# Expert layers of a two-layer decoder step: 200 tokens dense in full f32 from the landing ring, 64 tokens through gathered expert rows

## The chip, the cores and the metric

One core of one Trainium2 chip runs the whole step. The metric is device microseconds of that core, the median of repeated executions. Lower is better.

## The reference, cut to what matters

Two layers. Layer 0 is an mLSTM mixer, layer 1 a windowed attention; each is followed by a post-norm, a product-key expert layer (PEER) and another post-norm. There are 264 tokens (256 of a prompt, 8 samples), a model width D of 1024, and per expert layer 16,384 experts of which each token uses 8 heads x 16 = 128.

```
q = (xt @ w_q).reshape(T, 8, 2, 128)
sc = einsum('thpc,hpnc->thpn', q, subkeys)            # 128 scores per half
top_s, top_i = top_k(sc, 16)                          # then the best 16 of the 16 x 16 sums
gate = softmax(best_s); idx = 128 * i + j             # 128 experts per token
a = gelu(einsum('td,ted->te', x, u[idx]))
out = einsum('te,ted->td', a * gate, v[idx])
x = LayerNorm(ALPHA * x + out)
```

All inputs and outputs are f32. U and V of a layer are 64 MB each, so reading both whole is 128 units of 512 KB each, twice.

## The kernel before, in words

**Units and the ring.** Weights come in units of 512 KB (128 partitions x 1024 f32) through a ring of four slots, `raw`. SyncE issues one DMA for each unit as soon as its slot is released (line 424). The table `PHASES` says who releases: "pe" means the last matmul of the unit, "pool" and "dve" mean the engine that makes the low half.

**Three products.** Most weight stages split f32 in two rounded halves. ScalarE casts the high half (line 1008), GpSimd (line 1911) or VectorE (line 1422) subtracts to get the low half, into the four half-unit buffers of `split`. TensorE then makes high*high, high*low and low*high. The weight's halves of a projection or of U meet the activations' halves `xh` and `xl`; the halves of V meet `wsplit`, the halves of the coefficients (ScalarE line 1122, VectorE line 1599). Every matmul goes through a helper whose line is 434, so the rows of the profile carry L434 nearly everywhere; tiles and shapes tell them apart. Where an operand is plain f32, the profile shows two MATMUL instructions for one `mm` of the program.

**One expert layer, all in `peer(L)` of each engine.**

1. Sixteen units make the queries `pq` (264 columns). Eight small filler products (four `mm`) follow.
2. Scores: sixteen `mm` for the 8 samples at once (64 rows, token x head), then two tiles of 128 tokens with sixteen `mm` each. VectorE chooses: top 16 of each half, the 16 x 16 sums, the top 16 of those, and the indices (`choose`, lines 1430 to 1474), once for the samples and once for each tile.
3. Meanwhile TensorE does the 128 units of U for 256 tokens (`u_unit`: 24 matmuls of 256 columns; ScalarE applies Gelu, line 1071, and fills one row of ones, line 1087). Two PSUM banks take turns.
4. At unit 60 the choices are turned with transposes (lines 582 and 583). From unit 64 on, one gate set of 8 tokens is spread in every two units (`gate_set`, 8 `mm` of one-hot tables of 128 x 128 that VectorE writes, lines 1543 and 1548), and VectorE multiplies the gates into the matrix `w3` of 128 rows x 256 tokens (`apply`, line 1556), then the Gelu rows of units 64 on (`take_row`, line 1563). There are 32 sets.
5. The 128 units of V (`y_unit`: 12 matmuls of 512 columns). The output is token by d, in four banks. During this stage the 8 samples are done: 8 indirect DMAs fetch their 128 rows of U each (line 1972), 8 DMAs repeat a token's x over the partitions (line 1979), VectorE makes the dot products (line 1630), 8 more indirect DMAs fetch V rows (line 1983), and TensorE makes the sums (16 `mm` with a 32-column stationary side, then 8 `mm` to turn them).
6. The four banks are copied (lines 1153 and 1643), turned with 16 transposes (line 668), added to the residual (line 1384), and the norm sums them with a matrix of ones.

Of the kernel before, what the change touches and what calls it, by code (L numbers as in the profile page):

```python
# [13 lines left out]
P = 128  # L29
# [58 lines left out]
def n_split(n):  # L88
    return _before(n, "pool", "dve")
# [19 lines left out]
for _n, _c in (("ident", P), ("iota", P), ("ones", P), ("head_of", PH), ("token_of", NSM), ("fold_y", NSM)):  # L109
    CONSTS[_n] = (_at, _c)  # L110
    _at += _c
NCONST = _at
SETS = TP // 8
ROWS_S = PH * NSM


EXP_AT = 56
TURN_AT = 60
SPREAD_AT = 64
assert SPREAD_AT + 2 * SETS == NK and all(n % RING == 0 for n in (EXP_AT, TURN_AT, SPREAD_AT, NK))  # L120


DOTS_AT = 56
COEF_AT = 76
YS_AT = 100
YS_TURN_AT = 108
assert all(n % RING == 0 for n in (DOTS_AT, COEF_AT, YS_AT, YS_TURN_AT))
# [3 lines left out]
TILES = [(0, P), (P, P)]  # L131
# [7 lines left out]
def _build(nc, io, ctx):  # L139
# [41 lines left out]
    wsplit = rounded("wsplit", "scb", [P, 4, 2, TP])  # L181
    xh_f, xl_f, split_f, wsplit_f = (v[:].bitcast(F32) for v in (xh, xl, split, wsplit))
# [43 lines left out]
    turned = top[:, 0:3 * TP].rearrange("p (k t) -> p k t", k=3)  # L226
    gelu = top[:, 3 * TP:(3 + RING) * TP].rearrange("p (k t) -> p k t", k=RING)
# [96 lines left out]
    n_w3 = NK * TP  # L324
    w3 = big[:, 0:n_w3].rearrange("p (i t) -> p i t", t=TP)
    skeys = big[:, (NK - 5 * PH) * T:(NK - 5 * PH) * T + 2 * PH * NK].rearrange("p (h n) -> p h n", n=NK)
    pq = big[:, (NK - 4 * PH) * T:(NK - 2 * PH) * T].rearrange("p (h t) -> p h t", t=T)


    q_pad = big[:, SPREAD_AT * TP:SPREAD_AT * TP + 2 * PH * ROWS_S]  # L330
    carve = carver(big[:, n_w3:])
    top_s_s = carve(2, TOPK)
    top_iu_s = carve(2, TOPK, dt=U32)
    best_u_s = carve(1, TOPK, dt=U32)
    rank_f_s = carve(1, TOPK)
# [12 lines left out]


    x_t = big[:, n_w3 - 17 * NSM * DC:n_w3 - 16 * NSM * DC].rearrange("p (t c) -> p t c", c=DC)  # L350
    x_all = big[:, 0:2 * D].rearrange("p (s d) -> p s d", d=D)
    u_rows = big[:, 2048:2048 + NSM * D].rearrange("p (t d) -> p t d", d=D)
    v_rows = big[:, 10240:10240 + NSM * D].rearrange("p (t d) -> p t d", d=D)
    y_s = big[:, 2048:2048 + D]
    y_t = scb[:, 2048:4096].rearrange("p (a d) -> p a d", d=D)
    U_ROWS_FREE = (2048 + NSM * D) // TP
    V_ROWS_FREE = (10240 + NSM * D) // TP
    turned_bank = [pb[:, 0, :], pb[:, 1, :], pa[:, 0, :], pa[:, 2, :]]
    scores = scb.rearrange("p (a h n) -> p a h n", a=2, n=NK)
    score_of = [scores[:, 0], scores[:, 1]]  # L360
    hot = scb.rearrange("p (s k t n) -> p s k t n", s=2, k=2, t=8)

# [4 lines left out]
    low_done = {k: sem(f"low_done_{k}") for k in ("pool", "dve")}  # L367
# [8 lines left out]
    def turned_at(i):  # L376

        if i % 2 == 0:
            return pb[:, 0, :].rearrange("p (e s q) -> p e s q", e=4, s=1)
        return pb[:, 0:2, :].rearrange("p b (e s q) -> p (b e) s q", e=2, s=2)  # L380

# [46 lines left out]
    def _(pe):  # L428
# [115 lines left out]
        def peer(L):  # L544
# [7 lines left out]
            low0 = 2 * _before(base, "pool")  # L552
# [12 lines left out]
            last.then_inc(sem("scores_done"), 1)  # L565
            for a, (t0, n) in enumerate(TILES):
                if a:
                    pe.wait_ge(sem("scores_copied"), 2 * L + a)
# [3 lines left out]
                u_unit(0, a)  # L572
            u_unit(0, 2)
            u_unit(0, 3)
            with pe.Fori(1, TURN_AT // RING) as it:
                for k in range(RING):
                    u_unit(it, k)
# [1611 lines left out]
```

## Time and profile before

| | us |
|---|---|
| runs of the kernel (3) | 2251.63, 2252.30, 2252.32; median 2252.3 |
| span of the profiled execution, first to last instruction | 2251.2 |
| TensorE busy in it | 2210.3 (98%) |
| VectorE, ScalarE, GpSimd busy | 1489.0, 1130.5, 967.8 |
| layer 0: scores and U, to the first matmul of V | 465.8 to 898.5 |
| layer 0: V, to the first sum of the norm | 898.5 to 1255.2 |

Each profile row names line, engine, operation, the tile written and those read, and the shape. Durations of matmuls include the drain of the pipeline (about 0.28 us for a lone matmul of 128 or 256 columns), so the rate of a run of matmuls is read from starts, or from the length of the run less one drain, not from the mean. The profile gives no time of its execution beside the span; the span is 1.1 us under the median of the runs.

### The profile page before, as it was taken

To read this page: it belongs to the slowest core of one execution; us is meant where nothing else is said; L and a number is where in the kernel's file an instruction comes from. 1 tells how busy PE (TensorE), PEld (TensorE's weight loads), DVE (VectorE), ACT (ScalarE), POOL (GpSimd) and SP (SyncE) were. 2 spreads that over 40 slices of the span, in tenths; PEclk is the share of its full clock that TensorE was granted. 3 is DMA by queue.
4 is the path that set the end of the run, shared out by engine and by line. 5 is a ranking of instruction groups with operands and counts; after the bars stand their busy time and mean duration, and the time that the engine had idled before them with its cause. 6 is when DMAs were issued, how large, how long until landed. Compare 5 with 4: busy or idle time off the path is not lost.

```text
span 2251.2 us, 45116 instructions
## 1 busy us (share of the span) xinstructions
PE 2210.3 (98%) x14308; PEld 1938.0 (86%) x14308; DVE 1489.0 (66%) x3200; ACT 1130.5 (50%) x2251; POOL 967.8 (43%) x810
## 2 busy tenths in 40 slices
PE   9999999999999999999999989999999999999997
PEld 8955557899999999888878778999999998888876
DVE  6335554269739999666756653299289997667656
ACT  6633341456654434555555442466644445555554
POOL 7801111579986766010100542699877661012000
PEclk9999999999999999999999989999999999999999
DMA  6548997445554444667855624455544445578652
GB/s 258 182 183 357 359 362 286 155 141 188 185 168 144 137 148 140 191 213 277 315 180 187 188 90 131 142 186 187 177 150 140 140 142 175 194 284 282 237 171 101
DMA packets 113796, 443.03 MB, mean 197 GB/s; under 512 B 14813, under 2 KB 15557, under 8 KB 104249
## 3 DMA queue, kind: packets, MB, share of 16 engines
q1 hardware_dynamic: 92712, 335.38, 44.1%
q0 software_dynamic: 18640, 105.52, 12.4%
q10 hardware_dynamic: 2368, 1.15, 0.2%
q8 instruction: 45, 0.74, 0.1%
q14 instruction: 31, 0.25, 0.0%
HBM read 400.40 MB, written 41.57 MB: 196 GB/s over the span
## 4 chain that ended last, share of the span: by engine, by line
PE 93%; DVE 3%; ACT 2%; issue 2%; POOL 1%; ACTq 0%; POOLq 0%; DVEq 0%
PE pa L434 80%; PE pb L434 12%; POOL split L1911 1%; DVE big L1717 0%; ACT big L1320 0%; DVE big L1402 0%; DVE top L1400 0%; ACT split L1008 0%; DVE xl L1414 0%; POOL split L1919 0%; DVE halves L1717 0%; DVE big L1836 0%; DVE big L1832 0%; PE pb L748 0%; ACT big L1039 0%
## 5 line engine op out<-in xcount | busy, mean ns | idle before, releaser
L1008 ACT CAST split<-raw 128x512 fp32r<-128x512 f32 x1176 | 723.7, 622 | 856.5 <-PE pa L434 788.5
L434 PE MATMUL pa<-xh,split 128*128 128x256 f32 (+1 forms) x5280 | 962.0, 283 | 3.9 <-POOL split L1911 1.6
L1911 POOL TENSOR_TENSOR split<-raw,split 128x512 fp32r<-128x512 f32 x640 | 831.0, 1307 | 248.5 <-ACT split L1008 206.5
L434 PEld LDWEIGHTS pa<-xh,split 128*128 128x128 f32 x5280 | 816.0, 188 | 7.8 <-issue 5.5
L434 PE MATMUL pa<-xl,split 128*128 128x256 f32 (+1 forms) x2640 | 743.1, 281 | 2.4 <-DVE xl L1414 2.1
L434 PE MATMUL pa<-split,wsplit 128*128 128x512 f32 x3072 | 697.9, 389 | 0.0
L434 PEld LDWEIGHTS pa<-split,wsplit 128*128 128x128 f32 x3072 | 576.1, 188 | 121.2 <-issue 1.7
L1422 DVE TENSOR_TENSOR split<-raw,split 128x512 fp32r<-128x512 f32 x512 | 353.1, 692 | 246.9 <-ACT split L1008 246.9
L434 PEld LDWEIGHTS pa<-xl,split 128*128 128x128 f32 x2640 | 497.8, 189 | 5.7 <-DVE xl L1414 5.6
L1548 DVE TENSOR_SCALAR scb<-pa,top 128x128 f32<-128x128 f32 x512 | 168.3, 397 | 0.0
L1563 DVE TENSOR_TENSOR big<-big,top 128x256 f32 (+1 forms) x128 | 139.3, 1088 | 36.0 <-ACT top L1071 23.1
L434 PE MATMUL pa<-big,raw 128*128 128x264 f32 x640 | 151.5, 394 | 0.8 <-DVE big L1853 0.5
L434 PEld LDWEIGHTS pa<-big,raw 128*128 128x128 f32 x640 | 121.2, 192 | 27.5 <-issue 6.3
L434 PE MATMUL pb<-scb 128*128 128x128 f32 (+2 forms) x1056 | 133.8, 278 | 0.0
L434 PEld LDWEIGHTS pb<-scb 128*128 128x128 f32 (+1 forms) x1056 | 124.1, 191 | 3.2 <-issue 3.1
L1972 POOL DMA_INDIRECT big<-in_u_rows,big x16 | 16.8, 1047 | 226.9 <-DVE wsplit L1599 222.6
L1599 DVE TENSOR_TENSOR wsplit<-big,wsplit 128x256 fp32r<-128x256 f32 x256 | 107.2, 419 | 0.0
L1919 POOL TENSOR_TENSOR split<-raw,split 128x512 fp32r<-128x512 f32 x24 | 33.6, 1427 | 165.1 <-DVE big L1384 154.8
L1122 ACT CAST wsplit<-big 128x256 fp32r (+1 forms) x256 | 102.4, 401 | 0.0
L434 PE MATMUL pb<-big 128*128 128x128 f32 (+5 forms) x454 | 88.4, 410 | 2.3 <-DVE big L1646 1.2
L1556 DVE TENSOR_TENSOR big<-big,pb 128x1024 f32 (+1 forms) x64 | 77.2, 1206 | 9.7 <-PE pb L434 9.4
L434 PEld LDWEIGHTS pb<-big 128*128 128x128 f32 (+3 forms) x454 | 56.3, 180 | 29.7 <-issue 21.6
(285 smaller groups left out, 1551.9 us busy)
## 6 DMA issues: line engine op xcount, KB each, us to landing
raw<-in_units SPq DMA_DIRECT2D x636, 512.0 KB, 3.3
big<-in_state_in POOLq DMA_DIRECT2D x20, 1024.0 KB, 9.2
out_state_out<-big POOLq DMA_DIRECT2D x20, 1024.0 KB, 9.3
halves<-in_state_in POOLq DMA_DIRECT2D x12, 1024.0 KB, 8.8
out_state_out<-halves POOLq DMA_DIRECT2D x12, 1024.0 KB, 11.6
big<-x_rows POOLq DMA_DIRECT2D x16, 512.0 KB, 6.5
out_c_prompt<-big POOLq DMA_DIRECT2D x4, 1024.0 KB, 7.3
big<-in_skeys POOLq DMA_DIRECT2D x2, 1024.0 KB, 7.6
```

What stands on the lines that cost most here:

```text
L434: return pe.matmul(out, lhs, rhs, start=start, stop=stop)
L1008: nc.scalar.copy(split[:, 2 * (n % 2) + half, 0, :], ring[:, slot, half * 512:(half + 1) * 512]).then_inc(high_done, 1)
L1122: nc.scalar.copy(wsplit[:, i % 4, 0, :], big[:, bass.ds(it * (4 * TP) + i * TP, TP)] if it is not None else w3[:, i, :]).then_inc(sem("w_h ...
L1422: V.tensor_tensor(split[:, 2 * (n % 2) + half, 1, :], ring[:, slot, o], split_f[:, 2 * (n % 2) + half, 0, :], ALU.subtract).then_inc(low_d ...
L1548: last = V.tensor_scalar(hot[:, s % 2, 0, t, :], iota_p, i_col, g_col, ALU.is_equal, ALU.mult)
L1556: V.tensor_tensor(w, w, g, ALU.mult).then_inc(sem("gates_applied"), 1)
L1563: V.tensor_tensor(w, w, gelu[:, i % RING, :], ALU.mult).then_inc(sem("row_gated"), 1)
L1599: V.tensor_tensor(wsplit[:, i % 4, 1, :], big[:, bass.ds(it * (4 * TP) + i * TP, TP)], wsplit_f[:, i % 4, 0, :], ALU.subtract).then_inc(se ...
L1911: nc.gpsimd.tensor_tensor(split[:, v, 1, :], ring[:, (a + k) % RING, o], split_f[:, v, 0, :], ALU.subtract).then_inc(low_done["pool"], 1)
L1919: nc.gpsimd.tensor_tensor(split[:, v, 1, :], ring[:, u % RING, o], split_f[:, v, 0, :], ALU.subtract).then_inc(low_done["pool"], 1)
L1972: pool.indirect_dma_start(u_rows[:, t, :], None, io["u_rows"], bass.IndirectOffsetOnAxis(ap=pick_u[:, t:t + 1], axis=0)).then_inc(sem("u_g ...
```

## The change

- 200 of the 264 tokens stay dense (TD = 200); the other 64 (56 of the prompt and the 8 samples) go through gathered rows, in four groups of 16 tokens. A group has 128 rows: 8 heads x 16 tokens, one expert of each head for each token per step, hence 16 steps for each group, 64 for U and 64 for V.
- The dense part multiplies full f32: the stationary side is read straight from the ring slot, the moving side is `x` or a row of `w3` with 200 columns. The casts and subtractions of U and V are gone; TensorE itself releases the slots. `x` is completed after the norm by ScalarE (`x_whole`).
- V is multiplied the other way round, so its result is d by token and needs no transposes; the output copies are gone.
- 25 gate sets instead of 32, from unit 78 on. The turn of the choices is at unit 72, the exponentials at 68.
- x of each group is spread over the partitions by 8 `mm` (`spread_x`), with a copy before (`repeat_x`) and behind (`keep_x`) on ScalarE.
- U step: GpSimd issues the indirect DMA and multiplies the buffer of three steps earlier with x (128x1024); ScalarE adds it up (`add_dot`, placed behind the Gelu of unit i where pace(k + LEAD) + 5 <= i). V step: indirect DMA, and VectorE multiplies by the coefficient and adds (128x1024). Gathers are paced by `pace` against the units that TensorE has used, into 8 buffers. After each group 8 `mm` of 16 columns fold the 8 heads together (`fold`), and VectorE adds the result to x.

```diff
-PHASES = [("pool", U_IN, U_QKV), ("pe", U_QKV, U_PQ[0]), ("pool", U_PQ[0], U_V[0]), ("dve", U_V[0], U_KV),
-          ("pool", U_KV, U_BO), ("pe", U_BO, U_PQ[1]), ("pool", U_PQ[1], U_V[1]),
-          ("dve", U_V[1], N_UNITS)]
+PHASES = [("pool", U_IN, U_QKV), ("pe", U_QKV, U_PQ[0]), ("pool", U_PQ[0], U_U[0]), ("pe", U_U[0], U_KV),
+          ("pool", U_KV, U_BO), ("pe", U_BO, U_PQ[1]), ("pool", U_PQ[1], U_U[1]), ("pe", U_U[1], N_UNITS)]
...
+GS = 4
+TS = 16 * GS
+TD = T - TS
+SETS = TD // 8
+STEPS = TOPK * GS
+BUFFERS = 8
+LEAD = 3
+FIRST_LOOP = 8
+EXP_AT = 68
+TURN_AT = 72
+SPREAD_AT = NK - 2 * SETS
+PQ_ROW = 86
+GATED_AT = 76
+FOLD_AT = [168, 196, 224, 255]
+PACE = [(16, 0), (SPREAD_AT, 36), (NK, STEPS), (248, 2 * STEPS)]
...
             def u_unit(it, i):
+                pe.wait_ge(landed[i % RING], it * 16 + 16 * ((base + i) // RING + 1))
                 pe.wait_ge(evacuated, it * RING + (g0 + i - 1))
-                x_tile(pa[:, i % 2, 0:TP], "pool", it * (2 * RING) + (low0 + 2 * i + 2), n_split(base) + i, n=TP)
-
-            pe.wait_ge(sem("q_padded"), L + 1)
-            for p in range(2):
-                for h in range(PH):
-                    last = mm(scores_s[:, p, :], q_pad[:, (2 * h + p) * ROWS_S:(2 * h + p + 1) * ROWS_S],
-                              skeys[:, 2 * h + p, :], h == 0, h == PH - 1)
-            last.then_inc(sem("scores_done"), 1)
...
+            def gathered_scores():
+                pe.wait_ge(sem("q_padded"), L + 1)
+                for n in range(2 * GS):
+                    for hh in range(2):
+                        for h4 in range(4):
+                            hp = 2 * (4 * hh + h4) + n % 2
+                            last = mm(pb[32 * h4:32 * h4 + 32, n // 4, (n % 4) * NK:(n % 4 + 1) * NK],
+                                      q_pad[:, n // 2, hp, :], skeys[:, hp, :], hh == 0, hh == 1)
+                last.then_inc(sem("scores_done"), 1)
+            def tile_scores(a):
...
+            def spread_x(g):
+                if g < 2:
+                    pe.wait_ge(sem("scores_copied"), 3 * L + 3)
+                else:
+                    pe.wait_ge(sem("x_spread_kept"), GS * L + g - 1)
+                pe.wait_ge(sem("x_repeated"), GS * L + g + 1)
+                for c in range(DC):
+                    last = mm(pb[:, 2 * (g % 2) + c // 4, (c % 4) * P:(c % 4 + 1) * P],
+                              x_rep[g][:, c * P:(c + 1) * P], ident)
+                last.then_inc(sem("x_spread"), 1)
+            gathered_scores()
...
+            def v_unit(it, i, first=False, last=False):
+                pe.wait_ge(landed[i % RING], it * 16 + 16 * ((base + i) // RING + 1))
+                row = w3[:, i, :] if isinstance(it, int) else big[:, bass.ds(it * (RING * TD) + i * TD, TD)]
+                for c in range(DC):
+                    if first and c in (4, 6):
+                        pe.wait_ge(evacuated, group[0] - 1 + (c - 4) // 2)
+                    ins = pe.matmul(y_bank(c), ring[:, i % RING, c * P:(c + 1) * P], row,
+                                    start=first and c % 2 == 0, stop=last, skip_group_check=True)
+                    if last and c in (1, 3, 5):
+                        ins.then_inc(sem("y_done"), 1)
+                ins.then_inc(units_used, 1)
+            def v_units(a, b):
...
+            def fold(g):
+                pe.wait_ge(sem("y_ready"), GS * L + g + 1)
+                if g >= 2:
+                    pe.wait_ge(sem("y_folded_in"), GS * L + g - 1)
+                for c in range(DC):
+                    last = mm(pb[:, g % 2, c * 16:(c + 1) * 16], y_sum[g % 2][:, c * P:(c + 1) * P], cst("fold16"))
+                last.then_inc(sem("y_folded"), 1)
 
...
+            def add_dot(k):
+                act.wait_ge(sem("row_times_x"), STEPS * L + k + 1)
+                b = row_bufs[k % BUFFERS]
+                nc.scalar.activation(b, b, ACT.Identity, accum_out=dots[:, k:k + 1]).then_inc(sem("dot_done"), 1)
+                if k % TOPK == TOPK - 1:
+                    o = slice(k - TOPK + 1, k + 1)
+                    act.wait_ge(sem("dot_done"), STEPS * L + k + 1)
+                    nc.scalar.activation(dots_g[:, o], dots[:, o], ACT.Gelu).then_inc(sem("dots_gelu"), 1)
...
+                u_row(i)
+                while k < STEPS and pace(k + LEAD) + 5 <= i:
+                    add_dot(k)
+                    k += 1
...
+            for s in range(SETS):
+                apply(s)
+                if s + 2 < SETS:
+                    hot_j(s + 2)
                 if s:
-                    dve.wait_ge(sem("row_gated"), n_r + 2)
-                apply(0, s)
-                if s == 0:
...
+                for k in range(TOPK):
+                    q = STEPS + TOPK * g + k
+                    if k == TOPK // 2 and g:
+                        add_folded(g - 1)
+                    dve.wait_ge(row_landed[q % BUFFERS], rows_in(L, q))
+                    row, by = row_bufs[q % BUFFERS], coef[:, q - STEPS:q - STEPS + 1]
+                    if k == 0:
+                        ins = V.tensor_scalar(y, row, by, None, ALU.mult)
+                    else:
+                        dve.wait_ge(sem("row_added"), STEPS * L + q - STEPS)
+                        ins = V.scalar_tensor_tensor(y, row, by, y, ALU.mult, ALU.add)
+                    ins.then_inc(sem("row_added"), 1)
+                dve.wait_ge(sem("row_added"), STEPS * L + TOPK * (g + 1))
+                V.engine_nop().then_inc(sem("y_ready"), 1)
+            add_folded(GS - 1)
...
+            for q in range(2 * STEPS + LEAD):
+                if q < 2 * STEPS:
+                    if BUFFERS <= q < STEPS + BUFFERS:
+                        pool.wait_ge(sem("dot_done"), STEPS * L + q - BUFFERS + 1)
+                    elif q >= STEPS + BUFFERS:
+                        pool.wait_ge(sem("row_added"), STEPS * L + q - STEPS - BUFFERS + 1)
+                    pool.wait_ge(units_used, u0 + pace(q))
+                    table, pick, k = (io["u_rows"], pick_u, q) if q < STEPS else (v_table, pick_v, q - STEPS)
+                    pool.indirect_dma_start(row_bufs[q % BUFFERS], None, table, bass.IndirectOffsetOnAxis(
+                        ap=pick[:, k:k + 1], axis=0)).then_inc(row_landed[q % BUFFERS], 16)
+                k = q - LEAD
+                if 0 <= k < STEPS:
+                    if k % TOPK == 0:
+                        pool.wait_ge(sem("x_spread_kept"), GS * L + k // TOPK + 1)
+                    pool.wait_ge(row_landed[k % BUFFERS], rows_in(L, k))
+                    b = row_bufs[k % BUFFERS]
+                    nc.gpsimd.tensor_tensor(b, b, x_sp[k // TOPK], ALU.mult).then_inc(sem("row_times_x"), 1)
 
```

## Rows read from the trace of the kernel before

**Rows 1.** The page: busy time, share of the span and instructions of each engine.

```profile
PE 2210.3 (98%) x14308; PEld 1938.0 (86%) x14308; DVE 1489.0 (66%) x3200; ACT 1130.5 (50%) x2251; POOL 967.8 (43%) x810
```

**Rows 2.** Busy by stretch of layer 0; last columns: clock, DMA share, GB/s.

```profile
465.80:898.50 432.70, 432.30 (x3691) 431.78 (x3691) 362.06 (x891) 219.04 (x448) 329.81 (x253) 1.00 0.47 155
898.50:1255.20 356.70, 355.75 (x1602) 292.55 (x1601) 232.68 (x408) 200.04 (x388) 21.63 (x24) 1.00 0.65 224
```

**Rows 3.** ScalarE in order of time: two Gelu rows of successive U units.

```profile
500.13 0.38 ACT L1071 ACTIVATE big<-pa 128x256 f32 x1
...
502.97 0.38 ACT L1071 ACTIVATE big<-pa 128x256 f32 x1
```

**Rows 4.** Groups by line and shape, TensorE and its matmuls of V, 898.5 to 1255.2.

```profile
L434 PE MATMUL pa<-split,wsplit 128*128 128x512 f32 x1536 | 348.9, 389 | 0.0
```

**Rows 5.** TensorE in order of time: plain f32 runs, turns and gate sets of layer 0.

```profile
410.91 3.62 PE L434 MATMUL pb<-const 128*128 128x256 f32 x16
...
465.86 3.68 PE L434 MATMUL pa<-big 128*64 128x128 f32 x32 [0.50 <-DVE big L1509]
469.46 3.84 PE L434 MATMUL pb<-big 128*128 128x128 f32 x32
...
667.86 1.95 PE L434 MATMUL pb<-scb 128*128 128x128 f32 x16
...
675.30 1.95 PE L434 MATMUL pb<-scb 128*128 128x128 f32 x16
```

**Rows 6.** TensorE in order of time: the samples' sums, and the end of V.

```profile
1170.62 3.64 PE L434 MATMUL pb<-big 128*32 128x512 f32 x32
...
1196.08 1.84 PE L434 MATMUL pb<-const,big 128*128 128x8 f32 x16
...
1249.83 2.65 PE L434 MATMUL pa<-split,wsplit 128*128 128x512 f32 x11
1253.43 1.06 PE L668 MATMUL pb<-const,scb 128*128 128x128 f32 x8 [0.94 <-DVE scb L1643]
...
1255.20 3.73 PE L434 MATMUL pb<-big,const 128*128 128x264 f32 x16
```

**Rows 7.** VectorE in order of time: the padding of the queries; start and end of choosing tile 0.

```profile
465.18 0.53 DVE L1509 COPY big<-big 128x128 f32<-128x128 f32 x1 [42.67 <-ACT big L1057]
...
481.12 1.05 DVE L1430 MAX8 top<-scb 128x8 f32<-128x128 f32 x5
...
541.43 0.29 DVE L1474 TENSOR_TENSOR top<-top 128x128 f32<-128x128 f32 x1
```

**Rows 8.** Groups of VectorE in the gate stretch, 665 to 880.

```profile
L1548 DVE TENSOR_SCALAR scb<-pa,top 128x128 f32<-128x128 f32 x225 | 74.0, 396 | 0.0
L1563 DVE TENSOR_TENSOR big<-big,top 128x256 f32 (+1 forms) x58 | 64.1, 1105 | 15.9 <-ACT top L1071 9.8 <-DVE big L1556 6.1
L1543 DVE TENSOR_TENSOR scb<-pa,top 128x1024 f32<-128x1024 f32 x28 | 33.9, 1211 | 0.0
L1556 DVE TENSOR_TENSOR big<-big,pb 128x1024 f32 (+1 forms) x28 | 33.8, 1205 | 0.1
```

**Rows 9.** GpSimd: its subtraction while VectorE rests (606 to 638), and an indirect DMA.

```profile
L1911 POOL TENSOR_TENSOR split<-raw,split 128x512 fp32r<-128x512 f32 x23 | 29.7, 1290 | 2.9
...
1005.98 1.00 POOL L1972 DMA_INDIRECT big<-in_u_rows,big  x1 [0.30 <-issue]
```

**Rows 10.** Busy by stretch: eight gathers at once beside V's units.

```profile
1005.00:1030.00 25.00, 25.00 (x112) 20.67 (x112) 15.54 (x28) 14.49 (x29) 9.14 (x10) 1.00 1.00 386
```

**Rows 11.** Unit DMAs (line 424), issue to landing; windows 1059:1086, 1004:1025, 222:240.

```profile
DMA to landing us min/median/max: 3.8/4.8/5.8
...
DMA to landing us min/median/max: 6.9/7.1/7.3
...
DMA to landing us min/median/max: 8.0/9.6/10.5
```

**Rows 12.** The line of `take_row`: durations in ns, min/median/max.

```profile
L1563 DVE TENSOR_TENSOR big<-big,top x128: 410/1196/1399, 667.3 to 1877.0; 128x256 f32 x112, 128x256 f32<-128x256 f32 x16
```

More of the change, by code:

```diff
@@ L108 @@
 _at = 0
-for _n, _c in (("ident", P), ("iota", P), ("ones", P), ("head_of", PH), ("token_of", NSM), ("fold_y", NSM)):
+for _n, _c in (("ident", P), ("iota", P), ("ones", P), ("fold16", 16)):
     CONSTS[_n] = (_at, _c)
@@ L112, with pace @@
 NCONST = _at
[L113 to L127, printed above, removed]
+GS = 4
[13 more added lines that the diff above has]
+PACE = [(16, 0), (SPREAD_AT, 36), (NK, STEPS), (248, 2 * STEPS)]
+def pace(q):
+    for (u0, q0), (u1, q1) in zip(PACE, PACE[1:]):
+        if q < q1:
+            return u0 + (u1 - u0) * (q - q0) // (q1 - q0)
+    return PACE[-1][0]
 SLOTS = 5
@@ new lines, in _build @@
+    carve = carver(big[:, PQ_ROW * TD:n_w3])
+    pq = carve(2 * PH, T)
+    skeys = carve(2 * PH, NK)
+    q_pad = carve(GS, 2 * PH, 32)
+    carve = carver(big[:, n_w3:n_big - 2 * n_x])
+    n_own = (n_big - 2 * n_x - n_w3) // 1024
+    own_rows = [carve(D) for _ in range(n_own)]
+    dots = carve(STEPS)
+    dots_g = carve(STEPS)
+    coef = carve(STEPS)
+    best_s_s = carve(GS, TOPK)
+    sel_i_s = carve(STEPS)
+    sel_j_s = carve(STEPS)
+    pick_u = carve(STEPS, dt=U32)
+    pick_v = carve(STEPS, dt=U32)
@@ L361, in _build @@
     hot = scb.rearrange("p (s k t n) -> p s k t n", s=2, k=2, t=8)
+    y_sum = [scb[:, k * D:(k + 1) * D] for k in range(2)]
     landed = [sem(f"unit_landed_{k}") for k in range(RING)]
@@ L613, in peer @@
+            gate_set(0, 0)
+            gate_set(0, 1)
+            with pe.Fori(0, (SETS - 2) // 2) as it:
+                for s in range(2, 4):
+                    gate_set(it, s)
+            for s in range(2 + (SETS - 2) // 2 * 2, SETS):
+                gate_set(0, s)
             unit[0] += NK
             group[0] += NK
+            base = unit[0]
+            n_r = (NK - SPREAD_AT) * L
             pe.wait_ge(sem("gates_applied"), n0 + SETS)
-            base = unit[0]
-            low0 = 2 * _before(base, "dve")
@@ new lines, in peer @@
+            for k in range(RING):
+                v_unit(0, k, first=(k == 0))
+            at = RING
+            for g in range(GS):
+                to = FOLD_AT[g] - NK
+                if at < GATED_AT <= to:
+                    v_units(at, GATED_AT)
+                    at = GATED_AT
+                    pe.wait_ge(sem("row_gated"), n_r + NK - SPREAD_AT)
+                v_units(at, to // RING * RING)
+                for k in range(to // RING * RING, to):
+                    v_unit(0, k)
+                at = to
+                fold(g)
@@ L672, in _ @@
+            for k in range(at, NK):
+                v_unit(0, k, last=(k == NK - 1))
+            unit[0] += NK
         pe.wait_ge(sem("den_cleared"), 1)
@@ L1151, in peer @@
-            act.wait_ge(halves_used, 2 * (n0 + NK))
-            for half in range(2):
-                nc.scalar.copy(y_t[:, 0, half * 512:(half + 1) * 512], pa[:, half, :]).then_inc(sem("y_kept_act"), 1)
+            act.wait_ge(sem("scores_done"), 3 * L + 1)
+            nc.scalar.copy(scores_s.rearrange("p h n -> p (h n)"),
+                           pb[:, 0:3, :].rearrange("p b n -> p (b n)")[:, 0:2 * GS * NK]).then_inc(
+                sem("scores_copied"), 1)
+            u_row(0)
+            for a in range(2):
+                keep_scores(a)
+                u_row(a + 1)
@@ L1156, in _ @@
+            group[0] += NK
+            while k < STEPS:
+                add_dot(k)
+                k += 1
+            act.wait_ge(sem("y_ready"), GS * (L + 1))
         high_at(U_IN)
@@ L1415, in x_low @@
                 sem("x_ready"), 1)
-        def low(slot, n, count):
-            for half in range(2):
-                o = slice(half * 512, (half + 1) * 512)
-                dve.wait_ge(high_done, count + half)
-                V.tensor_tensor(split[:, 2 * (n % 2) + half, 1, :], ring[:, slot, o],
-                                split_f[:, 2 * (n % 2) + half, 0, :], ALU.subtract).then_inc(low_done["dve"], 1)
         def top16(vals, outs, idx, n):
```

513 lines of the change are left out of this document (176 added, 337 removed).

## The prediction, made before the changed kernel ran

> **What bounds the kernel now.** The page comes first: TensorE is busy 98% of the span, no other engine over 66% [rows 1]. Busy at 98% could still be slow work, so the stretches come next: in layer 0 TensorE is busy 432.30 of the 432.70 us of scores and U, 355.75 of the 356.70 us of V, at full clock (1.00, so 2.4 GHz) in both [rows 2]. The feeding engines are therefore hidden, and what counts is the time that TensorE's own instructions take, plus the short gaps at stage ends. Layer 1 runs the same program, so I work out one layer and double it.
>
> **The rate of one matmul.** Two Gelu rows of successive U units start 2.84 us apart [rows 3]: 24 matmuls of 256 columns, 118 ns each. 1536 matmuls of V take 348.9 us [rows 4]: 227 ns, 2.73 us for a unit of 12. Plain f32 puts two instructions in the profile for one product. A run of 16 with 256 columns lasts 3.62 us [rows 5]; less one drain (0.4) over 15 it is 215 ns. The 32 with 128 columns start 3.60 us apart from the next run [rows 5], 112 ns. Between the two, 200 columns give 112 + 72/128 x 103 = 170 ns. A new unit has 8 products, 16 instructions: **2.72 us**, in U and in V. Bounds: two passes of 200 columns at 2.4 GHz, 167 ns, give 2.67; the 12 ns that a halved matmul shows over its columns (118 less 107), put on 167, give 2.86. I take 2.72, since the plain rows on both sides of 200 show 2 to 5 ns over their columns.
>
> **The change, part by part, for one layer.**
>
> - *U products:* 128 x (2.84 - 2.72) = -15.6 us (-22 to +3). The casts, subtractions and rows of ones go, but they were hidden and gain nothing.
> - *V products:* 128 x (2.73 - 2.72) = -0.5 us (-7 to +17). The split of w3 was hidden too.
> - *Gate sets:* one set takes 1.95 - 0.28 + 0.11 = 1.78 us [rows 5]; the spacing of two sets, 7.44, less two units of 2.84 says 1.76. Seven fewer: -12.4 us.
> - *Scores of the gathered tokens:* 64 products (128 instructions) of 32 columns stationary, in place of 32 instructions in 3.60 us [rows 5]. The nearest row is the samples' sum, 32 instructions of 512 columns in 3.64 us [rows 6]; four bands of 32 columns run at once there, or it would have been 32 x 0.43. At a quarter of 112 ns, 128 instructions take 3.6 us. One after the other would be 14.3. I take 5, so +1.4 (0 to +10.7). The two tiles keep their 32 instructions each.
> - *Padding the queries:* the copy of 128 elements took 0.53 us, and TensorE waited 0.50 behind it [rows 5, 7]. Two copies of 512 elements follow the last query now. Between 0.53 for 128 and 1.2 for 1024 elements [rows 7, 8] I take 0.7 each, 1.4 for both: +0.9 (0 to +1.5).
> - *Spreading x:* four times 8 products against the unit matrix, 64 instructions at 112 ns: +7.1 us. Before it stand ScalarE's repeats and behind it its copies of 1024 elements, about the 1.2 us each that VectorE needs for as many [rows 8]; a unit of 2.72 us lies between two spreads. Three of the repeats come in one block, so +1.0 for one late bank (0 to +3).
> - *Turn of the choices:* two products fewer, -0.3 us.
> - *Folds:* four times 16 instructions, 1.8 us by the row of 8 columns [rows 6], 7.1 in all. The samples' sum (3.6) and its turn (1.7) go [rows 6]. +1.8 us.
> - *End of V:* the last V matmul ends at 1252.48, TensorE idles 0.94 us for a copy, turns, and starts the norm's sums at 1255.20 [rows 6]. Without copies and turns the sums can follow at once; VectorE's additions of the first six chunks fall into the last unit and the last two behind it, while TensorE sums the first six (6 x 0.45 us). -2.7 us (-3 to -1).
>
> Sum for a layer: -15.6 - 0.5 - 12.4 + 1.4 + 0.9 + 7.1 + 1.0 - 0.3 + 1.8 - 2.7 = **-19.3 us**, for both **-38.6**. The profiled execution has a span of 2251.2, 1.1 under the median of 2252.3, so 2212.6 for the span and 2213.7 for the median. I say 2214.
>
> **Costed at nothing, and the cover.**
>
> *Choosing.* Tile 0 took 60.6 us [rows 7]. Four heads on 128 rows are half a tile, some 31, and come first: picks at about 37 us after the scores, long before unit 16. Three choices end about 160 us in; unit 68 ends at about 205. Cover 45 us.
>
> *GpSimd in U.* A step is an indirect DMA (1.00 and 0.30 before the next) and a product of 1024 elements. Its subtraction of 512 takes 1.29 us [rows 9], so about 2.5: 3.8 us. The pace asks for 36 steps in 62 units, one each 4.68 us, later one each 6.4. `add_dot` stands 5 units (13.6 us) behind the gather that precedes its product. Gelu rows queue behind it on ScalarE, and TensorE waits for these with one bank spare; a late row would stop TensorE. By 3.8 in 4.68 it is not late. The memset and the products do not touch TensorE.
>
> *DMA.* A unit each 2.72 us is 193 GB/s, a gather of 512 KB each 4.68 us 112: 305 GB/s, 296 in V. Eight gathers at once beside V's units ran at 386 GB/s [rows 10]. A slot is now released when its unit is used, and must be full three units (8.16 us) later, less about 0.4 of SyncE. A unit landed in 3.8 to 5.8 us beside copies of 512 KB one each 5.4 us, and in 6.9 to 7.3 in the burst [rows 11]. Either fits.
>
> *VectorE in V.* 64 additions of 1024 elements, by the apply's 1.2 us [rows 8] 77 us in 340. The last gather is due at unit 246, its fold at 255: 24 us of cover for a landing and one addition.
>
> *The gate stretch.* For a set VectorE does apply 1.2, one-hot 1.2, eight more in 2.6 [rows 8], and two `take_row`. TensorE's period falls from 7.44 to 2 x 2.72 + 1.76 = 7.20 us. `take_row` lasts 0.41 us at best but 1.20 in the median [rows 12], while GpSimd subtracted 1.29 us pieces nearly without pause. Its pieces are 2.5 us now, but one in 6.4 us. A start meets one in 0.39 of cases and waits 1.25 on average: with 200 columns 0.35 + 0.5 for the first, 0.35 for the second. 5.05 + 1.2 = 6.3, under 7.20.
>
> The Trainium skill, in "SBUF — State Buffer", the section on the engine ports, says that a VectorE operation with two SBUF inputs and a GpSimd operation that reads SBUF lock each other out for the whole of the one that started first. The medians of 1.20 against 0.41 agree with it, and a lock makes longer pieces worse: that is the second rival.
>
> **Rivals.**
>
> 1. *Unit DMAs come late (slower).* The ring has one unit less of lead than the casts gave it. With 1 MB transfers queued in the mLSTM stage, units took 8.0 to 10.5 us to land [rows 11]. At the median of 9.6, plus 0.4, three units take 10.0 instead of 8.16: +0.61 us a unit, over the 232 units of a layer beside gathers +142 us, in all 2214 + 284 = 2498. It decides from a landing of 7.8 us; at 8.5 it costs 115 us, 2329. Against it: 305 GB/s is asked, 386 was given, and gathers are spaced. Chance 0.07.
> 2. *The lock makes VectorE the bound in the gate stretch.* At worst each set meets more than one piece of 2.5: 5.05 + 0.7 + 2.8 = 8.6 us against 7.20, +1.4 over 25 sets and two layers = +70: 2284. In the mild form, 0.4 us a set, 2234. For it: 7.46 us of work in 7.44 before. Against it: one piece in 6.4 us. Chance 0.10 for the mild form, 0.03 for one that ends slower than before.
> 3. *Plain f32 at 200 columns carries 12 ns.* +0.14 us x 256 = +36: 2250, no change. For it nothing but that no row has 200 columns. Chance 0.03.
> 4. *The score bands don't overlap, or GpSimd falls behind its pace.* +9 us a layer for the first; a GpSimd product of 4 us, a step of 5.3, is 22 us late after 36 steps, 8 more than its cover, in each layer. 2230. Chance 0.10.
>
> **How the numbers follow.** The forecast, TensorE still the bound with 19 us less in each layer, has 0.67: 2203 to 2225 by its bounds. The measurement of this kernel tells 0.2%, 4.5 us, from no change. Faster: 0.67 + 0.10 + 0.10 = 0.87. Same: rival 3 and edges, 0.04. Slower: 0.07 of rival 1 and part of rival 2, 0.09. The range takes in rival 4 and the mild rival 2 and leaves out 3 and the slow ones: 2202 to 2240.
>
> **What would show it.** Right: TensorE busy over 97%; U's Gelu rows 2.72 us apart; gate sets 7.2 apart; the first layer's U stretch near 415 us and V near 355; unit landings under 7.5 us. The length of the scores shows whether bands overlap. Wrong: TensorE idle with `raw` DMAs named (rival 1); gaps before gate sets with VectorE named, and `take_row` over 1.1 us (rival 2); a Gelu spacing of 2.86 (rival 3); ScalarE waiting for GpSimd's product (rival 4).

## The result and the profile after the change

The changed kernel takes **2199.39 us** (median of 4 runs, 2199.13 to 2201.15), the kernel before beside it 2251.97 (4 runs, 2250.62 to 2252.32). The ratio is 0.9768, with a 95% interval of 0.9755 to 0.9782: 52.6 us less, where 38 were forecast. The direction and the bound were right. The size was not: 2199.4 lies 14.6 us under the forecast of 2214, and 2.6 under the lower end of the range.

The first lines of the page after the change answer to [rows 1]:

```profile
span 2197.4 us, 36053 instructions
...
PE 2159.8 (98%) x13372; PEld 2014.8 (92%) x13372; DVE 1050.4 (48%) x2510; ACT 553.6 (25%) x1149; POOL 833.7 (38%) x636
```

TensorE is as full as before, and every feeding engine has lost work. The next view is busy time by stretch, layer 0 only: scores with U, then V. The columns are stretch, length, busy time (and instructions) of TensorE, its weight loads, VectorE, ScalarE and GpSimd, granted clock, DMA share, GB/s.

```profile
465.30:874.90 409.60, 409.60 (x2711) 409.32 (x2711) 287.74 (x876) 119.64 (x262) 217.13 (x126) 1.00 0.73 245
875.10:1228.60 353.50, 353.50 (x2114) 353.50 (x2113) 88.09 (x79) 10.62 (x19) 73.33 (x67) 1.00 0.85 285
```

Taken from the starts of TensorE's rows, the first stretch fell from 432.6 us to 409.6 and the second from 356.7 to 353.6 (the windows here and in [rows 2] are rounded), both without a gap on TensorE and at full clock (1.00, 2.4 GHz). Layer 1 repeats both lengths to 0.1 us. With the 0.5 us by which the scores start earlier, a layer has lost 26.6 us, and both layers 53.2 of the 53.8 between the two spans (2251.2 and 2197.4): nothing that matters happened elsewhere.

TensorE in order of time, start of layer 0 [rows 5], a gate set and the end of V [rows 6]:

```profile
465.33 3.70 PE L429 MATMUL pb<-big 128*32 128x128 f32 x128
468.96 2.97 PE L429 MATMUL pa<-big,raw 128*128 128x200 f32 x16
...
484.25 1.95 PE L429 MATMUL pb<-const,big 128*128 128x128 f32 x16
486.04 2.87 PE L429 MATMUL pa<-big,raw 128*128 128x200 f32 x16
488.75 1.95 PE L429 MATMUL pb<-const,halves 128*128 128x128 f32 x16
...
702.17 1.95 PE L429 MATMUL pb<-scb 128*128 128x128 f32 x16
703.95 5.58 PE L429 MATMUL pa<-big,raw 128*128 128x200 f32 x32
709.37 1.95 PE L429 MATMUL pb<-scb 128*128 128x128 f32 x16
...
1225.78 2.95 PE L648 MATMUL pa<-big,raw 128*128 128x200 f32 x16
1228.57 3.72 PE L429 MATMUL pb<-big,const 128*128 128x264 f32 x16
```

The 128 instructions of the gathered scores need 3.63 us until the next run starts: their bands overlap. No bracket with an idle time stands behind any of these rows: TensorE waits neither for the query copies, nor at the spreads (4.50 us from one to the next, 2.71 for the unit and 1.79 for the spread), nor at the end of V. The period of two gate sets is 7.20 us. The norm's sums follow the last V unit directly.

Why the scores start earlier is seen on ScalarE and VectorE. Eight filler instructions run on TensorE from 463.5 to about 465.4 us in both kernels. Here is the copy of the last query, then the padding, before ([rows 7] has its padding, at 465.18) and after:

```profile
463.66 1.14 ACT L1008 CAST split<-raw 128x512 fp32r<-128x512 f32 x2 [1.48 <-PE pa L434]
464.71 0.37 ACT L1057 COPY big<-pa 128x264 f32<-128x264 f32 x1
```

```profile
463.71 0.38 ACT L1084 COPY big<-pa 128x264 f32<-128x264 f32 x1 [2.52 <-PE pa L429]
...
464.19 0.76 DVE L1496 COPY big<-big 128x512 f32<-128x512 f32 x2 [41.91 <-ACT big L1084]
```

Before, two casts of a U unit stood ahead of that copy in ScalarE's queue. They are gone, the copy starts 1.0 us sooner, and the padding (464.19 to 464.95) ends while TensorE still works on the fillers. Layer 1 shows the same.

The Gelu rows of U on ScalarE [rows 3] give the new rate, 16.24 us for six units, **2.707 us** each:

```profile
561.98 0.34 ACT L1100 ACTIVATE big<-pa 128x200 f32<-128x200 f32 x1 [1.33 <-PE pa L429]
...
578.22 0.34 ACT L1100 ACTIVATE big<-pa 128x200 f32<-128x200 f32 x1 [1.33 <-PE pa L429]
```

Unit DMAs from issue to landing (minimum, median, maximum in us), in U (540 to 690), the gate stretch (700 to 860) and V (900 to 1160), to be laid beside [rows 11]:

```profile
DMA to landing us min/median/max: 3.3/4.8/6.8
...
DMA to landing us min/median/max: 3.1/4.3/5.7
...
DMA to landing us min/median/max: 3.2/4.7/6.8
```

And groups after the change: VectorE in the gate stretch (700 to 860), then GpSimd in most of U (480 to 870) [rows 8, 9, 12]:

```profile
L1540 DVE TENSOR_TENSOR big<-big,pb 128x1024 f32<-128x1024 f32 x22 | 26.9, 1222 | 35.2 <-PE pb L429 35.2
...
L1548 DVE TENSOR_TENSOR big<-big,top 128x200 f32<-128x200 f32 x44 | 17.4, 437 | 0.0
```

```profile
L1938 POOL TENSOR_TENSOR big<-big,x_rows_sb 128x1024 f32<-128x1024 f32 x31 | 73.4, 2368 | 0.6
...
L1930 POOL DMA_INDIRECT halves<-in_u_rows,big x32 | 33.1, 1033 | 63.3 <-PE pa L429 56.7 <-ACT big L1119 5.3 <-issue 1.1
```

VectorE now waits for TensorE's gates (35.2 us over 22 sets), so it has slack. `take_row` (now line 1548) takes 437 ns in the mean. GpSimd takes 2.37 us for a product, as forecast (2.5), and waits for its pace (57 us of idle time before these 32 gathers end with TensorE's units): it is not late.

### The profile page after: what moved, and what is told of

The parts are those of the page before. It is cut to its first block, busy times and chain, and to the rows that moved or that the text cites. A ratio compares the mean times of both kernels' runs of the same rounds, so it can differ in the third digit from the quotient of the medians.

```text
span 2197.4 us, 36053 instructions
## 1 busy us (share of the span) xinstructions
PE 2159.8 (98%) x13372; PEld 2014.8 (92%) x13372; DVE 1050.4 (48%) x2510; ACT 553.6 (25%) x1149; POOL 833.7 (38%) x636
## 4 chain that ended last, share of the span: by engine, by line
PE 93%; DVE 3%; issue 1%; ACT 1%; POOL 1%; POOLq 0%; ACTq 0%; DVEq 0%
PE pa L429 49%; PE pa L648 32%; PE pb L429 13%; POOL split L1859 1%; DVE big L1665 0%; ACT big L1325 0%; DVE big L1406 0%; DVE top L1404 0%; DVE xl L1418 0%; POOL split L1867 0%; DVE halves L1665 0%; DVE big L1784 0%; DVE big L1780 0%; PE pb L764 0%; ACT big L1055 0%
## 5 line engine op out<-in xcount | busy, mean ns | idle before, releaser
L429 PE MATMUL pa<-big,raw 128*128 128x200 f32 (+1 forms) x4736 | 855.6, 341 | 0.8 <-DVE big L1801 0.5
L429 PEld LDWEIGHTS pa<-big,raw 128*128 128x128 f32 x4736 | 811.8, 190 | 27.9 <-issue 6.7
L648 PE MATMUL pa<-big,raw 128*128 (+1 forms) x4096 | 695.2, 333 | 0.0
L648 PEld LDWEIGHTS pa<-big,raw 128*128 128x128 f32 x4096 | 692.7, 190 | 0.0
L429 PE MATMUL pa<-xh,split 128*128 128x264 f32 x1184 | 218.9, 285 | 3.3 <-POOL split L1859 1.6
L1024 ACT CAST split<-raw 128x512 fp32r<-128x512 f32 x152 | 87.5, 617 | 464.7 <-DMA raw<-in_units 396.6
L429 PEld LDWEIGHTS pa<-xh,split 128*128 128x128 f32 x1184 | 183.7, 188 | 6.7 <-issue 4.5
L1859 POOL TENSOR_TENSOR split<-raw,split 128x512 fp32r<-128x512 f32 x128 | 163.5, 1301 | 51.6 <-ACT split L1024 51.4
L429 PE MATMUL pa<-xl,split 128*128 128x264 f32 x592 | 169.5, 286 | 2.4 <-DVE xl L1418 2.1
L1938 POOL TENSOR_TENSOR big<-big,x_rows_sb 128x1024 f32<-128x1024 f32 x64 | 152.7, 2386 | 1.2
L1100 ACT ACTIVATE big<-pa 128x200 f32<-128x200 f32 x156 | 52.6, 337 | 283.9 <-PE pa L429 283.9
L429 PEld LDWEIGHTS pa<-xl,split 128*128 128x128 f32 x592 | 111.5, 188 | 5.7 <-DVE xl L1418 5.6
```

Of the source, the lines that this page charges most:

```text
L429: return pe.matmul(out, lhs, rhs, start=start, stop=stop)
L648: ins = pe.matmul(y_bank(c), ring[:, i % RING, c * P:(c + 1) * P], row, start=first and c % 2 == 0, stop=last, skip_group_check=True)
L1024: nc.scalar.copy(split[:, 2 * (n % 2) + half, 0, :], ring[:, slot, half * 512:(half + 1) * 512]).then_inc(high_done, 1)
L1100: nc.scalar.activation(out, pa[:, i % 2, 0:TD], ACT.Gelu).then_inc(evacuated, 1)
L1859: nc.gpsimd.tensor_tensor(split[:, v, 1, :], ring[:, (a + k) % RING, o], split_f[:, v, 0, :], ALU.subtract).then_inc(low_done["pool"], 1)
L1938: nc.gpsimd.tensor_tensor(b, b, x_sp[k // TOPK], ALU.mult).then_inc(sem("row_times_x"), 1)
```

## The experiments

Theory A is the prediction's: in the expert layers TensorE's own instructions are the time, and all else is hidden. The rivals are late unit DMAs, a VectorE or GpSimd that binds, and gathers that cost something unseen. All edits are to the changed kernel. Stage lengths are read from TensorE's rows in order of time: "U" is from the first product of the scores to the first of V (409.64 us in the changed kernel), "V" is from there to the norm's sums (353.6). The first six experiments have one run each. How far single runs scatter is seen in the kernel before, which gave 2248.97 to 2254.02 us in the seven runs beside two of them; the stage lengths are steadier.

**One more product in each unit of U.**

```
                 pe.wait_ge(evacuated, it * RING + (g0 + i - 1))
+                mm(pa[:, i % 2, 0:TD], ring[:, i % RING, 0:P], x[:, 0, 0:TD])
                 for k in range(DC):
```

> One product of 200 columns more in each of the 256 units of U (made first, then overwritten by the first of the eight; the output stays). Theory A, TensorE's own instructions set the time in U: +256 x 0.338 = +87 us on the 2199 of the changed kernel, 2286. Theory B, in U something else (the landing of units, a Gelu row, the gates) sets part of the pace and TensorE only looks full: the added product is partly hidden, +20 to +70.

Measured: 2285.73 us (the kernel before beside it 2253.91). U is 452.95, that is 43.3 longer or 0.338 us a unit, 169 ns for each instruction; V is unchanged. The added work shows in full: there is no slack in which a part could have hidden, so no wait bounded U. Theory A.

**The same in V.**

```
                 row = w3[:, i, :] if isinstance(it, int) else big[...]
+                mm(pb[:, 3, 0:TD], ring[:, i % RING, 0:P], row)
                 for c in range(DC):
```

> One product of 200 columns more in each of the 256 units of V, into a PSUM bank that nobody reads. Theory A: +87 us, 2286. Theory B, V at 289 GB/s is paced by the landing of units and gathers: the added product is partly hidden, +20 to +70.

Measured: 2284.52 us. V is 396.57, 43.0 longer, 0.336 us a unit; U is 409.98. Theory A holds for V too.

**U products with 256 columns** (56 of them made and not used).

```
-                    last = mm(pa[:, i % 2, 0:TD], ring[...], x[:, k, 0:TD],
+                    last = mm(pa[:, i % 2, 0:TP], ring[...], x[:, k, 0:TP],
```

> The eight products of a unit of U take 256 columns, Gelu still reads 200; the other 56 columns are made and not used. This is the price of plain f32 for all prompt tokens in U. Theory A: an instruction of 256 columns takes 215.5 ns by the filler products, a unit 3.45 us against 2.71, +0.74 x 256 = +189 us, 2388, so that U in plain f32 without the gathered tokens would be 0.6 us a unit slower than the 24 halved products (2.84) of the kernel before. Rival: plain f32 has an overhead for each instruction that does not grow with the columns (weights), and 200 and 256 differ by less than the columns say: +0.5 a unit or less, +130.

Measured: 2390.31 us; U is 505.21, V unchanged. The Gelu rows of this run, on ScalarE:

```profile
561.07 0.34 ACT L1100 ACTIVATE big<-pa 128x200 f32<-128x200 f32 x1 [3.12 <-PE pa L429]
564.52 0.34 ACT L1100 ACTIVATE big<-pa 128x200 f32<-128x200 f32 x1 [3.12 <-PE pa L429]
567.98 0.34 ACT L1100 ACTIVATE big<-pa 128x200 f32<-128x200 f32 x1 [3.12 <-PE pa L429]
```

3.454 us a unit, 215.9 ns an instruction. From 200 to 256 columns an instruction gains 46.7 ns, 0.834 ns a column, which is two cycles at 2.4 GHz. So an f32 instruction costs 2 cycles a column and 2.5 ns: 169.2 at 200, where the prediction's interpolation said 170. This settles rival 3: there is no constant of 12 ns. At 256 columns, the size that the kernel before had in U, a unit takes 3.45 us in plain f32 against 2.84 by halves [rows 3].

So the gain on TensorE comes from the 56 columns fewer and not from plain f32. An estimate: 24 halved instructions of 200 columns at one cycle a column and the same 11 ns would be 2.27 us, 0.44 less than plain f32 takes. What plain f32 gives is idle feeding engines: the two subtractions of a unit alone are 2 x 1.29 = 2.58 us of GpSimd [rows 9], more than those 2.27, and GpSimd has the gathers to do as well. No run separates the two parts of the change, so this split is argued, not shown.

**The four score bands one after another.**

```
-                for n in range(2 * GS):
-                    for hh in range(2):
-                        for h4 in range(4):
+                for h4 in range(4):
+                    for n in range(2 * GS):
+                        for hh in range(2):
```

> The 64 products of the gathered scores in another order: all 16 of one band of 32 output partitions, then the next band, instead of four bands in turn. Theory A: successive products of different bands overlap and those of the same band do not, so the scores take up to 14.3 us a layer instead of 3.6: +10.7 in each, +21 us, 2220. Rival: the overlap is not what makes them short (small stationary sides are cheap by themselves): no change, 2199.

Measured: 2215.89 us. TensorE in order of time:

```profile
465.58 12.94 PE L429 MATMUL pb<-big 128*32 128x128 f32 x128
478.45 2.97 PE L429 MATMUL pa<-big,raw 128*128 128x200 f32 x16
```

12.87 us to the next start instead of 3.63, 9.2 a layer, 18.5 for both. The run is 16.5 longer, because the part between the layers happened to be 2.1 us shorter in it (more on that below). The rival falls: neighbouring instructions in different bands of 32 columns run at once, also in f32, and the order of the loops is what buys it. Why one band after another takes 12.87 us (101 ns an instruction) and not 14.3 stays open.

**No gathers.** Each gather becomes a memset of its buffer; the gathered experts' part of the output is left out, all other work stays.

```
-                    pool.indirect_dma_start(row_bufs[q % BUFFERS], None, table, ...)
+                    nc.gpsimd.memset(row_bufs[q % BUFFERS][:, :], 1.0).then_inc(...)
```

> Each of the 256 indirect DMAs is replaced by a GpSimd memset of the same buffer; the gathered experts' part of the result is left out, every multiplication, sum, spread and fold stays. Theory A, gathers are wholly hidden: 2199, within 2 us. Theory B, their traffic slows the units or the engines: faster by more than 4 us.

Measured: 2194.35 us. U and V are 409.64 and 353.6, unchanged to 0.1 us, though 134 MB of traffic are gone: inside the layers the gathers cost nothing. The 5 us lie between the layers, and look like this (the attention's last products, 128 instructions; here, then in the changed kernel):

```profile
L429 PE MATMUL pa<-big,raw x128: 386/386/490, 1320.8 to 1349.1; 128*128 128x264 f32 x128
```

```profile
L429 PE MATMUL pa<-big,raw x128: 386/386/809, 1323.3 to 1354.0; 128*128 128x264 f32 x128
```

The longest takes 809 ns in place of 490, since the clock had fallen to half. By its time alone the run answers to theory B (more than 4 us faster), by the stage lengths to A. The part between the layers, from the end of V in layer 0 to the scores of layer 1, is 186.7 us in the changed kernel and 181.9 here, and over the traces it goes with the time that TensorE's granted clock spends at the lower of its two levels (1.2 and 2.4 GHz) in that part:

| run | at the lower clock, us | between the layers, us |
|---|---|---|
| no gathers | 3.4 | 181.9 |
| one more product in V; 80 tokens | 6.8 | 183.7, 183.7 |
| 256 columns; bands in turn; doubled traffic | 10.2 | 184.9, 184.6, 185.0 |
| changed kernel; one more product in U | 13.7 | 186.7, 186.6 |
| 96 tokens | 17.1 | 187.5 |

Runs that all gather differ by 3.9 us for this reason, and the kernel before by 5 us from run to run. So the 5 us are no price of gathering that these runs could show; that the run without gathers has the least of all is one observation.

**Twice the gather traffic.** Beside each gather GpSimd issues a copy of 512 KB within HBM.

```
                     pool.indirect_dma_start(row_bufs[q % BUFFERS], None, table, ...)
+                    pool.dma_start(io["scratch"][2 * STEPS * L + q], io["units"][U_U[L] + q]).then_inc(...)
```

> Beside each gather a plain DMA of 512 KB from HBM to HBM on the same queue, into a scratch tensor that nobody reads: some 410 GB/s are asked in units 16 to 78 of U and 395 in V, where 386 was the most seen. Theory A with the first rival's mechanism: landings of units pass 7.7 us and TensorE begins to wait; the stretches take what the bytes take, U's +10 a layer, V's +10 to +30, in all +30 to +80, 2230 to 2280, with raw DMAs named before TensorE. Theory B, three units of lead hold: under +5.

Measured: 2222.64 us, under the expected span of times. U is 417.6 and 413.4, V 359.2 and 361.4: 25 us in the layers, beside a part between them that is 1.7 shorter. TensorE's waits, and the landing of units in U (540 to 690) and V (900 to 1100):

```profile
PE pa L648 <- DMA raw<-in_units: 7.4, 14, 1.7
PE pa L429 <- DMA raw<-in_units: 5.0, 13, 0.7
```

```profile
DMA to landing us min/median/max: 4.1/7.6/9.3
...
DMA to landing us min/median/max: 3.2/6.7/9.3
```

```profile
540.00:690.00 150.00, 146.07 (x846) 141.78 (x846) 85.70 (x267) 49.84 (x114) 122.46 (x93) 1.00 1.00 399
900.00:1100.00 200.00, 198.16 (x1171) 195.49 (x1170) 48.52 (x43) 0.34 (x3) 62.33 (x78) 1.00 0.99 388
```

The named waits are 12.4 us. Counted by starts, against 169 ns an instruction, 110 products of units begin late and lose 26 us together, about what the layers gained in length: idle time counts only from the end of the previous instruction, drain included.

Rival 1's mechanism exists, and shows with the DMA share at 1.00 and 399 GB/s. The prediction's price for it does not fit: it went by the median landing and began at 7.8 us, so for medians of 7.6 and 6.7 it gives nothing. It is the late ones, up to 9.3 us, that stop TensorE. A median of 8.5 (priced at 115 us) or 9.6 was not reached in any run. The changed kernel, with 4.8 us in the median, 6.8 at most and 303 GB/s in U, is well on the near side.

**80 tokens gathered.** Nothing but TensorE's instructions binds, so more of them can go: five groups, 184 columns, 23 gate sets.

```
-GS = 4
+GS = 5
-FOLD_AT = [168, 196, 224, 255]
-PACE = [(16, 0), (SPREAD_AT, 36), (NK, STEPS), (248, 2 * STEPS)]
+FOLD_AT = [164, 188, 212, 236, 255]
+PACE = [(10, 0), (SPREAD_AT, 43), (NK, STEPS), (248, 2 * STEPS)]
...
```

> Five groups of 16 tokens (80) gathered, 184 dense, 23 gate sets; gathers start at unit 10, folds at 164, 188, 212, 236 and 255. Theory A, TensorE is still the bound: 184 columns give (368/2.4 + 2.5) x 16 = 2.49 us a unit, -0.217 x 512 = -111 us; two gate sets fewer in a layer -7, one spread and one fold more +7, scores +2: -109 on 2199, 2090. Rival, the DMA queues (210 + 132 GB/s in U, 210 + 140 in V) or GpSimd's step (3.4 to 3.7 us against 3.9 to 4.1 asked) become the bound: a unit landing over 7.1 us or a late product stops TensorE, and less than half of it is gained, over 2145.

Measured: **2094.88 us** (4 runs, 2092.32 to 2098.28), ratio to the kernel before 0.9303 (0.9286 to 0.9321). U is 382.7 and 385.0, V 328.8 and 328.7. Units land in 5.4 us (median, U), at 333 GB/s, and TensorE's idle time for them is 1.9 us in the whole run. Theory A: 2090 was expected.

**96 tokens gathered**, to find where it stops. The same edit with six groups (168 columns, 21 gate sets), and 96 steps of U paced up to V's unit 6.

> Six groups: 96 tokens by gathered rows, 168 dense, 21 gate sets; gathers from unit 12 on, 96 for U until V's unit 6, 96 for V until unit 250 (V's 122). By TensorE's instructions alone, with 16 x (140 + 2.5) ns = 2.28 us for a unit, a layer is: U 128 x 2.28 + scores of the gathered 5.5 + scores of the tiles 7.1 + six spreads 10.7 + turn 0.5 + 21 sets 37.4 = 353 us, V 128 x 2.28 + six folds 10.6 + sums 1.0 = 303 us; the version with 80 tokens had 384 and 329, so 2 x 57 less: 1981 us (theory A: TensorE stays the bound). Theory B: this is where the covers end. GpSimd needs 3.5 us for a step of U, 96 of them are 336 us, in the 330 us that are left from unit 12 to V's unit 6 less its memset of 8 us; and in V units ask 524 KB each 2.28 us (230 GB/s) and gathers 96 x 512 KB in 265 us (190 GB/s), 420 GB/s in all, where the run with doubled traffic got 418 at most. Then units land after more than 6.84 us (three units of 2.28), TensorE waits for raw, and a layer is 10 to 40 us longer than by A: 2000 to 2060 us.

Measured: **2049.99 us** (4 runs, 2048.07 to 2052.55), ratio 0.9103 (0.9087 to 0.9118): faster again, by 45 us where the instructions alone promised 114. Theory B holds. U is 372.3 and 372.7 (353 by A), V 317.8 and 316.3 (303). TensorE's waits in this run:

```profile
PE pb L429 <- DVE scb L1530: 13.3, 23, 0.7
PE pa L429 <- DMA raw<-in_units: 10.9, 17, 1.5
PE pa L648 <- DMA raw<-in_units: 7.9, 16, 1.1
```

```profile
540.00:690.00 150.00, 143.81 (x990) 140.75 (x989) 108.85 (x343) 67.85 (x156) 142.57 (x85) 1.00 0.98 361
900.00:1100.00 200.00, 196.51 (x1349) 190.39 (x1349) 87.69 (x78) 0.00 (x0) 71.23 (x67) 1.00 1.01 390
```

SyncE's unit DMAs, whose times of issue show how fast units are used, in V (880 to 1150) with 64 and with 96 tokens gathered:

```profile
L419 SPq DMA_DIRECT2D raw<-in_units x98: 332/333/333, 880.7 to 1148.6; - x98
```

```profile
L419 SPq DMA_DIRECT2D raw<-in_units x108: 332/333/333, 882.6 to 1149.4; - x108
```

97 intervals of 2.762 us and 107 of 2.493. Three folds of 1.8 lie in the first stretch and five in the second; without them a unit takes 2.71 and 2.41 us, where 168 columns ask for 2.28. The DMA engines are full (1.01, 390 GB/s), and TensorE keeps stopping for units: by its starts, units that come late cost 30 us in the two V stages and 19 in U. Another 19 go to gate sets that wait for VectorE. Together that is the 67 us by which the stages are longer than theory A has them. In the gate stretch GpSimd works without a break, and `take_row` is back where it was before the change, at 1166 ns in the mean with a median of 326. VectorE in 700 to 830:

```profile
L1548 DVE TENSOR_TENSOR big<-big,top 128x168 f32<-128x168 f32 x36 | 40.6, 1166 | 0.0
L1524 DVE TENSOR_TENSOR scb<-pa,top 128x1024 f32<-128x1024 f32 x18 | 21.8, 1211 | 0.0
L1540 DVE TENSOR_TENSOR big<-big,pb 128x1024 f32<-128x1024 f32 x18 | 21.7, 1206 | 2.6 <-PE pb L429 2.6
```

## Why the prediction was right and wrong

Right: what bounds the kernel. TensorE is 98% busy, the two added-product runs price its time at one for one, and the run without gathers shows nothing else in either stage. Of the rivals, 3 falls by the 256-column run; 1 and 2 do not occur at this size and show beyond it, at 96 tokens; of 4 the bands overlap and GpSimd keeps its pace.

Wrong: the size. Spans and starts of TensorE's rows give for one layer, in us (the first line cannot be split without a choice of where a set begins):

| step | forecast | measured |
|---|---|---|
| U products and seven gate sets | -28.0 | -29.3 |
| V products | -0.5 | -1.8 |
| scores of the gathered tokens | +1.4 | 0 |
| padding the queries | +0.9 | -0.5 |
| spreading x | +7.1 | +7.15 |
| a late bank | +1.0 | 0 |
| turn of the choices | -0.3 | -0.8 |
| folds against samples' sums | +1.8 | +1.5 |
| end of V | -2.7 | -2.9 |
| sum | -19.3 | -26.6 |

Nearly every term errs to the same side. Half of the error comes from one place, the step that failed: the three costs put at the start of a layer (scores, padding, late bank), +3.3 us forecast and -0.5 measured. That is 3.8 us a layer and 7.6 of the 14.6.

- *Scores:* "At a quarter of 112 ns, 128 instructions take 3.6 us ... I take 5": they took 3.63.
- *Padding the queries:* +0.9 forecast, -0.5 measured, for two reasons, worth some 0.6 and 0.8 us by these rows. "I take 0.7 each": both copies together took 0.76, 0.38 for 512 elements from SBUF to SBUF; the 1.2 us at the upper end came from VectorE rows of another kind (two inputs, one of them in PSUM). The other reason is a wait read wrongly. "The casts ... go, but they were hidden and gain nothing" holds inside the stage and fails at its start: two casts stood ahead of the last query's copy. Without them the padding starts 1.0 us sooner and ends beneath the filler products. The prediction put the 0.50 us that TensorE waited down to the copy, and added the whole length of the new copies to it.
- *A late bank:* +1.0 was taken without a row; the spreads show no idle time.
- *The rate of a unit.* 2.72 was taken, 2.707 (U) and 2.710 (V) measured. A hundredth of a microsecond, times 256 units, is 2.6 us a layer, the first two lines of the table. The gate sets themselves came out as forecast: their period is 7.20 us.
- *The turn of the choices*, 0.52 us where 1.29 stood, and the folds and the end of V give another 1.0.

The range failed by a step of its own: "2203 to 2225 by its bounds". The terms' lower bounds, as the prediction gives them, sum to -35.8 us a layer (-22, -7, -12.4, 0, 0, +7.1, 0, -0.3, +1.8, -3), which is 2181. The end of 2203 stood at a third of the way from the forecast to that, in effect a guess that errors would cancel. They could not, because the unseen costs at the start had been taken above their nearest rows, so that several small prudences pointed the same way. With scores at 3.6, the copies at 0.53 each and no late bank the forecast would have been 2208, and a low end summed from the bounds would have held 2199.4.

One rival was mispriced. "+0.14 us x 256 = +36: 2250, no change" counts the units of one layer; U and V of both layers have 512, so rival 3 would have cost 72 us: 2286, slower than before. It did not occur, so nothing hung on it.

The lock between VectorE and GpSimd was weighed as rival 2. In the gate stretch after the change (700 to 860) `take_row` has a minimum of 353 ns, a median of 359 and a maximum of 1600, so most starts met no product, and the mean of 437 ns is under the 600 forecast. The Trainium skill, in "SBUF — State Buffer", lists the VectorE and GpSimd port pair among its terms as exclusive and held for the full instruction. The run with 96 tokens agrees: the same line lasts up to 3.2 us, and 1166 ns in the mean (318 at best), once GpSimd works without a break.

## What to carry to other kernels

When a profile shows one engine full and the rest hidden, price the change by that engine's instructions, take each unseen cost at its nearest row, and keep prudence for the range alone; then sum the bounds of the terms instead of setting the ends by feel. Work that is hidden inside a stage can still be exposed at its start: look at what stands ahead of the operation that TensorE waits for there. Test the cover of the hidden work by growing it: 80 gathered tokens gave another 105 us, and 96 gave 45 more while waits for DMAs and for VectorE arrived together. Where products use 32 of the array's columns, order the loops so that neighbours lie in different bands.

## What the runs showed of the hardware that was not expected

- A plain f32 product of TensorE is two instructions of 2 cycles a column and 2.5 ns each (169.2 ns at 200 columns, 215.9 at 256); the halved products before carry some 11 ns (118 at 256) over their columns at one cycle each. For 256 columns that is 431 ns in plain f32 against 354 for three halved products: 22% more on TensorE, in exchange for all casts and subtractions.
- With the DMA share at 0.99 to 1.01, traffic over windows of 150 and 200 us was 399 and 388 GB/s with doubled traffic and 390 with 96 tokens; the highest slice of a page (a fortieth of the span) has 418. At 340 GB/s (80 tokens) units still landed in 5.5 us.
- TensorE's clock falls between the layers in every trace here, for 3.4 to 17.1 us (the table above). Two stretches of the changed kernel, in the attention stage behind a pause of 4 us on TensorE, and the same time in the run without gathers:

```profile
1310.00:1320.00 10.00, 9.75 (x70) 9.26 (x71) 2.48 (x5) 1.70 (x3) 2.35 (x3) 0.72 0.53 211
1320.00:1330.00 10.00, 9.48 (x38) 7.76 (x36) 1.63 (x5) 0.00 (x0) 0.00 (x0) 0.59 0.01 2
```

```profile
1310.00:1320.00 10.00, 9.84 (x85) 9.35 (x85) 3.08 (x8) 1.62 (x3) 2.27 (x3) 0.84 0.52 211
1320.00:1330.00 10.00, 9.48 (x45) 7.92 (x44) 1.72 (x4) 0.00 (x0) 0.00 (x0) 1.00 0.24 68
```

Means of 0.72 and 0.59 are 13.8 us at the lower level of 1.2 GHz, and 0.84 and 1.00 are 3.2 us. Half of the difference is 5.3 us, near the 4.8 by which the two differ between the layers. The pause ahead of it is the same in both (4.0 us, for a result of ScalarE), and so it is in the other traces; why the clock then stays low for a different time is open. Gathers alone do not make the long fall, since the kernel before has it too (longest instruction 809 ns). A single run of this kernel can differ by 0.2% with no cause in its edit.
